# Moving the y additions and the finishing of layer norm between engines, with the router's weighing, two row stores and fillers

### What does this kernel compute?

```python
ada = (c @ w_ada[l] + b_ada[l])[:, None, :]
sh1, sc1, g1, sh2, sc2, g2 = jnp.split(ada, N_ADA, axis=-1)
h = x * (1.0 + sc1) + sh1
proj = h @ w_in[l]
...
for m, o in enumerate((o_a, o_b, o_c, o_d)):       # four attention mixers
    gate = jax.nn.sigmoid(h @ w_merge_gate[l, m])
    term = gate * (o.reshape(B, S, MIX_WIDTH) @ w_branch[l, m])
    mixed = term if mixed is None else mixed + term
y = mixed @ w_out[l]
x = _layer_norm(DN_ALPHA * x + g1 * y, ln1_g[l], ln1_b[l])
h2 = x * (1.0 + sc2) + sh2
y2 = _grouped_moe(h2, w_router, b_router, ...)      # 16 experts, two per token
x = _layer_norm(DN_ALPHA * x + g2 * y2, ln2_g[l], ln2_b[l])
...
def _layer_norm(x, g, b):
    mu = jnp.mean(xf, axis=-1, keepdims=True)
    var = jnp.mean(jnp.square(xf - mu), axis=-1, keepdims=True)
    return (xf - mu) * lax.rsqrt(var + LN_EPS) * g + b
```

### Which lines change?

Six things are changed together:

- The modulation rows are stored to memory from their transposed form (`ada_c`) with one element per descriptor; the two transposes on TensorE and the two copies on ScalarE are gone.
- At the end, y_low is multiplied by its weight on ScalarE and added on GpSimd, in place of one combined operation on VectorE; the additions stand ahead of GpSimd's gathers of y_high.
- The last operation of the second layer norm is split for tiles 0 to 2: scaling on ScalarE, addition on GpSimd. Tile 3 stays on VectorE.
- `weigh` is merged into `place`, so the weights of pair 0 are made before the copy of hT.
- `to_x1(t)` stands one tile later on GpSimd; three of the four are now ahead of the scatters, before it was two.
- More fillers (16, 6, 14, 38 and 9 become 20, 0, 20, 44 and 18), and ScalarE converts the first expert's up weights behind the loads of the scattered rows.

```diff
...
@@ -450,8 +450,8 @@
                     else:
                         chunk_load(j - CHN, m, step)
                     if not step and j == 4:
-                        sp.wait_ge(cond_rows, 1)
-                        sp.dma_start(ada_rows[0:3].rearrange("c (k p) -> (c k) p", p=P), stage[0:3 * KC, :]).then_inc(ada_out, 16)
+                        sp.wait_ge(ada2_r, 3)
+                        sp.dma_start(ada_rows[0:3].rearrange("c (k p) -> p c k", p=P), ada_c[:, 2:5, :], allow_slow_non_contiguous=True).then_inc(ada_out, 16)
                     if not step and j == 6:
                         sp.wait_ge(ada_out, 16)
                         for dst, src in ((sh2_row, ada_rows[1]), (sc2_row, ada_rows[2]),
@@ -496,8 +496,8 @@
             sp.wait_ge(logits_r, STEPS * MIXERS)
             sp.dma_start(w_o[:, 1], w_out[:, :, 512:1024]).then_inc(out_in[1], 16)
             sp.dma_start(bc[:, 0], ada_rows[0].partition_broadcast(P)).then_inc(g1_in, 16)
-            sp.wait_ge(cond_rows, 2)
-            sp.dma_start(ada_rows[3].rearrange("(k p) -> k p", p=P), stage[0:KC, :]).then_inc(late_out, 16)
+            sp.wait_ge(ada2_r, MIXERS)
+            sp.dma_start(ada_rows[3].rearrange("(k p) -> p k", p=P), ada_c[:, 5, :], allow_slow_non_contiguous=True).then_inc(late_out, 16)
             sp.wait_ge(pj_full, PJ_END)
             for row, name in enumerate(("ln1_g", "ln1_b")):
                 sp.dma_start(bc[:, 2 + row], a[name][0].partition_broadcast(P)).then_inc(post_in, 16)
@@ -727,8 +727,6 @@
                     mm.then_inc(qk_full, 1)
 
                 def turn(q):
-                    if q == 0 and isinstance(n, int) and n == MIXERS - 1:
-                        pe.wait_ge(cond_rows, 1)
                     pe.wait_ge(prob_r, STEPS * n + 2 * q + 2)
                     if q >= 1:
                         pe.wait_ge(probT_r, PSTEPS * n + q)
@@ -785,9 +783,7 @@
             mixer(0, indexer=True)
             with pe.Fori(1, 3) as n:
                 mixer(n)
-            pe.transpose(tr_ps[0][0:3 * KC, 0:P], ada_c[:, 2:5, :].rearrange("p c k -> p (c k)"), eye[:]).then_inc(cond_full, 1)
             mixer(3)
-            pe.transpose(tr_ps[0][0:KC, 0:P], ada_c[:, 5, :], eye[:]).then_inc(cond_full, 1)
 
             def out_proj(t, half):
 
@@ -801,8 +797,6 @@
 
             def turn_x1(t):
 
-                if t == 0:
-                    pe.wait_ge(cond_rows, 2)
                 pe.wait_ge(x1_r, t + 1)
                 if t:
                     pe.wait_ge(h2_ready, 2 * t)
@@ -850,11 +844,10 @@
 
             count(0)
             pe.wait_ge(pj_free[0], PJ_END // 2 + ST)
-            keep_busy(16)
+            keep_busy(20)
             turn_x1(ST - 1)
-            keep_busy(6)
             router(ST - 1)
-            keep_busy(14)
+            keep_busy(20)
             count(1)
             keep_busy(6)
 
@@ -959,9 +952,9 @@
                     for slot in range(2):
                         expert(slot, 2 * g + slot, g)
             with pe.Else():
-                keep_busy(38)
+                keep_busy(44)
                 sel_turn(0, 0)
-                for i in range(9):
+                for i in range(18):
                     pe.matmul(banks[4][:, 0:P], ones[:], ones[:], start=True, stop=True)
                 pe.wait_ge(hs_lo_r, 1)
                 sel_product(banks[2], 0, 0, 0, range(4), edge=True).then_inc(g_used, 1)
@@ -1070,12 +1063,7 @@
             mixer(0, indexer=True)
             with act.Fori(1, 3) as n:
                 mixer(n)
-            act.wait_ge(cond_full, 1)
-            act.activation(stage[0:3 * KC, :], tr_ps[0][0:3 * KC, 0:P], ACT.Copy).then_inc(cond_rows, 1)
             mixer(3, last=True)
-            act.wait_ge(cond_full, 2)
-            act.wait_ge(ada_out, 16)
-            act.activation(stage[0:KC, :], tr_ps[0][0:KC, 0:P], ACT.Copy).then_inc(cond_rows, 1)
 
             act.wait_ge(post_in, 16 * 6)
             for row in (2, 3):
@@ -1155,6 +1143,11 @@
                     w_high(1 - slot, e + 1, 0)
                 y_store(1 - slot, e - 1)
 
+            def scale_tile(t):
+                act.wait_ge(rstd_r, ST + t + 1)
+                act.wait_ge(norm_r, ST + t + 1)
+                act.activation(tokens[:, t, :], tokens[:, t, :], ACT.Copy, scale=rstd[:, t:t + 1]).then_inc(scaled_r, 1)
+
             act.wait_ge(most_r, 1)
             most_act = act.value_load(most_i[0:1, 0:1], min_val=0, max_val=S)
             with act.If(most_act > CAP):
@@ -1167,10 +1160,10 @@
                         act.activation(silu_t[:, f % 2, :], banks[2 * (f % 2)][:], ACT.Silu).then_inc(silu_r, 1)
             with act.Else():
                 w_high(0, 0, 0, edge=True)
-                w_high(0, 0, 1)
                 act.wait_ge(scattered, 16 * 2 * ST)
                 sel_load(0, 0)
                 sel_load(1, 1)
+                w_high(0, 0, 1)
                 h_sel(0, 0)
                 sel_load(0, 2)
                 silu_of(0)
@@ -1188,12 +1181,17 @@
                 w_high(1, E - 1, 2, (0, 1), edge=True)
                 hid_high(E - 1)
                 w_high(1, E - 1, 2, (2, 3), edge=True)
+                for t in range(ST):
+                    act.wait_ge(y_low_in[t], 16)
+                    act.activation(y_low[:, t, :], y_low[:, t, :], ACT.Copy, scale=wt[:, 0, t:t + 1]).then_inc(y_scaled, 1)
                 for h in range(2):
                     act.wait_ge(y_sel_r, 2 * (E - 1) + 1 + h)
                     cut = slice(512 * h, 512 * h + 512)
                     act.dma_start(y_rows[:, E - 1, cut], y_sel[:, 1, cut]).then_inc(y_out[1], 16)
                 for slot in range(2):
                     act.wait_ge(y_out[slot], 16 * (E // 2 + slot))
+                for t in range(ST - 1):
+                    scale_tile(t)
 
 
         @block.vector
@@ -1413,9 +1411,8 @@
                     dve.wait_ge(pj_free[half], PJ_END // 2 + 1 + t)
                     dve.scalar_tensor_tensor(out=tokens[:, t, span], in0=tokens[:, t, span], scalar=ALPHA,
                                              in1=gated[:, half, :], op0=ALU.mult, op1=ALU.add).then_inc(res_step, 1)
-                if 1 in halves:
-                    dve.wait_ge(res_step, 2 * t + 2)
-                    layer_norm(t, 0)
+                dve.wait_ge(res_step, 2 * t + 2)
+                layer_norm(t, 0)
 
             step = [0]
 
@@ -1499,7 +1496,8 @@
             def place(pair):
 
                 tiles = slice(PAIR * pair, PAIR * pair + PAIR)
-                biased = r["biased"][:, tiles, :]
+                score_r, biased, m_, comb = (r[k][:, tiles, :] for k in ("score", "biased", "m", "comb"))
+                top, inv = one["a"][:, tiles], one["b"][:, tiles]
                 dve.wait_ge(count_full, pair + 1)
                 if pair:
                     link(dve.tensor_reduce(most[:], sc_ps[1][:, ST * E:ST * E + E], AX_X, ALU.max))
@@ -1510,12 +1508,6 @@
                 of_chosen(slot_f, biased, tiles)
                 dve.tensor_copy(slot_i[:, 2 * PAIR * pair:2 * PAIR * (pair + 1)].rearrange("p (t c) -> p t c", c=2),
                                 slot_f[:, :, tiles].rearrange("p c t -> p t c")).then_inc(slots_r, 1)
-
-            def weigh(pair):
-
-                tiles = slice(PAIR * pair, PAIR * pair + PAIR)
-                score_r, m_, comb = (r[k][:, tiles, :] for k in ("score", "m", "comb"))
-                top, inv = one["a"][:, tiles], one["b"][:, tiles]
                 link(dve.tensor_tensor(comb, m_, score_r, ALU.mult))
                 link(dve.tensor_reduce(top, comb, AX_X, ALU.add))
                 link(dve.reciprocal(inv, top))
@@ -1536,10 +1528,8 @@
             place(0)
             dve.wait_ge(h2t_full, 2 * ST)
             dve.tensor_copy(hT[:, 4:8, (ST - 1) * P:S], tr_ps[1][:].rearrange("p (k n) -> p k n", k=4)).then_inc(h2_ready, 1)
-            weigh(0)
             choose(1)
             place(1)
-            weigh(1)
 
             def w_low(slot, e, which, us, edge=False):
 
@@ -1635,26 +1625,9 @@
                 w_low(1, E - 1, 2, (0, 1), edge=True)
                 hid_low(E - 1)
                 w_low(1, E - 1, 2, (2, 3), edge=True)
-                def add_low(t):
-                    dve.wait_ge(y_low_in[t], 16)
-                    dve.scalar_tensor_tensor(out=tokens[:, t, :], in0=y_low[:, t, :], scalar=wt[:, 0, t:t + 1],
-                                             in1=tokens[:, t, :], op0=ALU.mult, op1=ALU.add).then_inc(y_added, 1)
-
-                def finish(t):
-                    dve.wait_ge(rstd_r, ST + t + 1)
-                    dve.wait_ge(norm_r, ST + t + 1)
-                    parts = 2 if t == ST - 1 else 1
-                    for h in range(parts):
-                        cut = slice(D // parts * h, D // parts * (h + 1))
-                        dve.scalar_tensor_tensor(out=tokens[:, t, cut], in0=tokens[:, t, cut], scalar=rstd[:, t:t + 1],
```

(35 more changed lines are left out.)

### Where does the old version spend its time?

One profiled execution on the slowest core, in us unless ns is written; L12 is line 12 of the kernel. 1 busy time (PEld: TensorE's weight loads), 2 busy tenths in 40 slices (PEclk: granted clock), 3 DMA queues, 4 the chain that ended last, 5 costly groups with the idle time before them and its releaser, 6 DMA issues.

```text
span 950.1 us, 12260 instructions
## 1 busy us (share of the span) xinstructions
PE 871.8 (92%) x4355; PEld 684.5 (72%) x4355; DVE 639.0 (67%) x1002; ACT 449.2 (47%) x642; POOL 308.4 (32%) x179
## 2 busy tenths in 40 slices
PE   4599999999999999999999999699999999999940
PEld 4377777787778877787778456688888888888830
DVE  4637655385354834473474347769999999999958
ACT  1244554514463354523544011427886886876710
POOL 0425334453538635477444232440000000000034
PEclk9889999999999999999999999799999999999985
DMA  8935347244643555437645741949999999999753
GB/s 295 338 116 180 115 143 244 91 131 146 220 168 110 147 185 204 149 90 234 205 149 199 272 155 35 408 153 380 398 397 402 399 397 399 401 397 398 300 179 130
DMA packets 134981, 224.68 MB, mean 236 GB/s; under 512 B 8852, under 2 KB 70664, under 8 KB 134684
## 3 DMA queue, kind: packets, MB, share of 16 engines
q1 hardware_dynamic: 127884, 198.99, 59.7%
q10 hardware_dynamic: 4752, 16.78, 4.5%
q0 software_dynamic: 2304, 8.39, 2.4%
HBM read 209.16 MB, written 23.17 MB: 245 GB/s over the span
## 4 chain that ended last, share of the span: by engine, by line
PE 62%; DVE 15%; issue 10%; POOL 7%; SPq 3%; ACT 2%; DMA 1%; POOLq 0%; DVEq 0%; ACTq 0%
PE sc_both L902 6%; PE sc_both L904 6%; PE sc_both L903 6%; PE pj_both L798 6%; PE pj_both L656 4%; PE pj_both L658 4%; PE pj_both L657 4%; PE bank L934 3%; PE bank L935 3%; PE bank L936 3%; DVE arena L1293 2%; POOL arena L1704 2%; DVE best L1291 2%; DVE w_lo L1550 2%; POOL wlo L1681 2%
## 5 line engine op out<-in xcount | busy, mean ns | idle before, releaser
L1681 POOL TENSOR_TENSOR wlo<-arena,whi 128x1024 fp32r<-128x1024 f32 x64 | 154.0, 2410 | 232.0 <-ACT whi L995 217.2
L656 PE MATMUL pj_both<-h_hi,whi 128*128 128x512 f32 x448 | 180.1, 402 | 3.1 <-POOL wlo L1681 2.1
L658 PE MATMUL pj_both<-h_hi,wlo 128*128 128x512 f32 x448 | 174.8, 390 | 0.0
L657 PE MATMUL pj_both<-h_lo,whi 128*128 128x512 f32 x448 | 174.6, 390 | 0.0
L1550 DVE TENSOR_TENSOR w_lo<-arena,w_hi_u 128x1024 fp32r<-128x1024 f32 x96 | 120.9, 1307 | 1.8 <-ACT w_hi_u L1122 1.8
L1550 DVE TENSOR_TENSOR w_lo<-arena,w_hi_g 128x1024 fp32r<-128x1024 f32 x96 | 112.1, 1217 | 3.0 <-ACT w_hi_g L1122 3.0
L1782 POOL DMA_INDIRECT arena<-y_slots,slot_i x8 | 8.9, 1109 | 288.3 <-DMA y_slots<-soft 286.5
L656 PEld LDWEIGHTS pj_both<-h_hi,whi 128*128 128x128 f32 x448 | 84.1, 188 | 24.7 <-issue 6.6
L904 PE MATMUL sc_both<-w_lo,hs_hi 128*128 128x512 f32 x256 | 100.0, 391 | 0.0
L1122 ACT ACTIVATE w_hi_g<-arena 128x1024 fp32r<-128x1024 f32 x96 | 95.2, 1056 | 8.4 <-issue 8.4
L1122 ACT ACTIVATE w_hi_u<-arena 128x1024 fp32r<-128x1024 f32 x96 | 95.3, 1055 | 4.9 <-DVE soft L1570 3.4
(11 more groups left out here) (224 smaller groups left out, 1615.0 us busy)
## 6 DMA issues: line engine op xcount, KB each, us to landing
arena<-in_w_exp_gate SPq DMA_DIRECT2D x16, 2048.0 KB, 15.4
arena<-in_w_exp_up SPq DMA_DIRECT2D x16, 2048.0 KB, 16.4
arena<-in_w_exp_down SPq DMA_DIRECT2D x16, 2048.0 KB, 15.7
arena<-in_w_ada SPq DMA_DIRECT2D x48, 512.0 KB, 5.2
arena<-in_w_merge_gate SPq DMA_DIRECT2D x32, 512.0 KB, 3.8
arena<-in_w_in SPq DMA_DIRECT2D x28, 512.0 KB, 4.2
arena<-row_bias SPq DMA_DIRECT2D x16, 640.0 KB, 5.5
x_slots<-in_x SPq DMA_DIRECT2D x16, 512.0 KB, 5.0
```

Source lines behind the costliest of these rows:

```text
L656: pe.matmul(ps[:], whi[:, slot, k, :], h_hi[:, k, :], start=(k == 0), stop=False)
L657: pe.matmul(ps[:], whi[:, slot, k, :], h_lo[:, k, :], start=False, stop=False)
L658: mm = pe.matmul(ps[:], wlo[:, slot, k, :], h_hi[:, k, :], start=False, stop=(k == KC - 1))
L1681: pool.tensor_tensor(wlo[:, slot], raw[:, slot], whi[:, slot].bitcast(F32), ALU.subtract).then_inc(lo_r, 1)
```

### How fast was the old version?

| | before |
|---|---|
| median of 3 runs | 951.93 us |
| the profiled execution's own time | 951.93 us |
| its span | 950.1 us |
| PE busy | 871.8 us (92%) |
| VectorE (DVE) busy | 639.0 us (67%) |
| ScalarE (ACT) busy | 449.2 us (47%) |
| GpSimd (POOL) busy | 308.4 us (32%) |
| chain that ended last | PE 62%, DVE 15%, issue 10%, POOL 7%, SPq 3% |
| mean granted TensorE clock | 0.968 |

### What was expected?

It took TensorE to bound mixers and experts and VectorE the end, where GpSimd would take over; 951.9 + 10 (end) + 1.5 (router stretch, net) = 963.4 us, predicted as 963 us, range 957 to 969.

### What happened to the run time?

New time over old: 1.0163, so slower.

The kernel after takes 966.98 us (median of 4 runs, 966.43 to 968.58), against 951.18 us for the kernel before in the same comparison. The ratio is 1.0163, 95% interval 1.0139 to 1.0186. The profiled execution took 967.01 us.

The account below looks back on a forecast made before the run.

Parts of the forecast that it names:

- up to 2 us and a net 1.5 us for the whole stretch: Last router tile: copy of hT, fillers and GpSimd's addition cost time, fewer additions beside w_lo give some back; net +1.5 us.
- one addition now stands beside the last layer norm; up to 2 us again: Router stretch: one GpSimd addition falls beside VectorE's last layer norm, costing up to 2 us.
- The about 2 us that the prediction took off again: Ahead of the first expert: only one tile of GpSimd additions is left where four w_lo took 13.27 us.
- The longer fillers by up to 0.4 us: Router stretch: the larger number of fillers delays the copy of hT by up to 0.4 us.
- Weighing the first pair before the copy of hT delays that copy by about 1.1 us: Router stretch: making pair 0's weights first delays the copy of hT by about 1.1 us.
- I expect those to hide: Mixers and experts: two scattered stores replace two small transposes and hide behind TensorE, at no cost.
- The end, +10 us: Behind the last expert: GpSimd replaces VectorE as the limit; root(3) ends 8.5 us late, 10 us with drawn-out additions.
- The late gathers, +3.3 us in the sum: End: four y_low additions precede GpSimd's y_high gathers, which start near 923.3 us and not 920.10 us; +3.3 us.
- 6.5 us plus a surcharge: End: per tile, root 2.8, scaling 1.2 and addition 2.5 us, three times, plus additions drawn out by VectorE's work.
- the prediction's 5.25 us: End: VectorE's time for a tile, against which GpSimd's 6.5 us was set.
- root(0) at 932.0 us: End: starting point of the three GpSimd-paced tiles, from which root(3) was put near 954.7 us.
- TensorE sets the time in the experts: Mixers and experts: TensorE is the limit, so the change was expected to hide there.

### Why the number was right and most of its terms were not

- **That the kernel would be slower, 963 us in a range of 957 to 969.** It took 966.98 us, 15.8 us more than before. The direction and the range were right, but by luck in good part: they rest on errors of opposite sign. The end was put 6.8 us too high; the router stretch was put 5.7 us too low, and the mixers and the experts, at nothing, 2.7 and 2.0 us too low.
- **The main cause, for which the prediction had up to 2 us and a net 1.5 us for the whole stretch: GpSimd's order in the router stretch,** from the third tile's router product to the first expert's first product. The stretch grew by 7.20 us, from 41.58 to 48.78 us, nearly half of the 15.1 us of span. In the kernel after, GpSimd multiplies and adds the previous tile (`to_x1(t - 1)`) directly behind `root(t)`, at the very time at which VectorE finishes the layer norm of tile t; VectorE's operation took 3.35 us instead of 1.28 us and its small shift 2.31 us instead of 0.15 us. In the kernel before, `to_x1(t)` first waited for the step of ScalarE that writes the tile; that of tile 1 ran from 568.14 to 572.92 us, with VectorE idle. With GpSimd's order alone put back the kernel took 959.97 us, ratio 1.0088 (1.0056 to 1.0120) instead of 1.0163, and the stretch 42.76 us; with that order as the only change to the kernel before it took 956.70 us, ratio 1.0049 (1.0032 to 1.0066), its router stretch 4.3 us longer. The failed step is "one addition now stands beside the last layer norm; up to 2 us again": it counted one operation of GpSimd beside one of VectorE, where there were two beside two, at the last two tiles. At the last tile they cost 4.2 us; of the same at the tile before it 2.6 us are exposed as well, since VectorE's choice of the first pair stands ahead of the last residual. The about 2 us that the prediction took off again had the right size: with the order as the only change, 2.0 us of 6.4 us came back ahead of the first expert.
- **"The longer fillers by up to 0.4 us".** Mis-sized as well. No filler stands any more between the last transposes and the last tile's router product; TensorE idled 3.59 us, and the product took 3.60 us at a granted clock of 0.50 instead of 1.86 us at 1.00. With the numbers and places of the fillers alone put back the idle time was 0.54 us, the product 1.96 us, and the stretch 3.7 us shorter. This is largely made by the slow order: with the order put back too, the fillers were worth 0.6 us (42.76 to 42.19 us).
- **"Weighing the first pair before the copy of hT delays that copy by about 1.1 us".** The timelines have 1.0 us between the shift and the copy. How much of it reaches the first expert wasn't tried alone: with order and fillers put back, 0.6 us were left over the 41.58 us of before, for the weighing and the later up weights together, one trace each.
- **"I expect those to hide" of the two scattered stores.** Wrong. The first took 19.0 us to land and held up the weight chunk behind it (16.2 us against 4.0 us), for which ScalarE waited 4.7 us and TensorE, behind it, 3.5 us. The third router product started 2.68 us later. With whole-row stores put back it started at 589.34 us, as before (589.36 us), and the kernel's ratio was 1.0115. The five profiled kernels with scattered stores reach it at 590.84 to 593.77 us, the three without at 587.26 to 589.36 us. The spread of 2 to 3 us within each group goes with the granted clock in the mixers (0.96 from 500 to 548 us in the kernel before, 1.00 in the kernel with only the order changed), so 2.7 us is the size of one pair and not a sharp figure. Among kernels with the same clock there it is 3.6 to 4.8 us at 1.00 (590.84 to 592.04 against 587.26 us) and 4.4 us at 0.96 (593.77 against 589.36 us), which makes 2.7 us rather too small.
- **The end, +10 us.** It measured +3.2 us (33.70 to 36.94 us), and with the y_low additions and the finishing of the norm put back on VectorE it was 33.65 us. The mechanism was right: four additions run ahead of the y_high gathers, and GpSimd sets the pace afterwards. Two sizes were off. The late gathers, +3.3 us in the sum, were worth 0.1 us: they started 1.3 us later behind the last expert's output, and landed 1.2 us faster; beside them VectorE was idle, where before it was adding. The additions and the finishing weren't tried apart, so these shares are read from the timelines. And the pace cost 3.2 us, where the sum has the rest of its 10 us: from the end of one tile's root to the next it took 6.46, 6.17 and 5.19 us, a mean of 5.9 us and not 6.5 us plus a surcharge. Before it took 4.06, 5.29 and 5.27 us; the prediction's 5.25 us fits the last two. The additions were drawn out to 3.1 us as assumed, but the root's two small operations shrank from 2.8 us to 1.8 us for the middle tiles and 0.9 us for the last: the second took 0.57 us beside VectorE's statistics, and 1.46 us beside an operation with two tensor inputs. The sum also has a slip: root(0) at 932.0 us, three tiles of 6.5 us and a root of 2.8 us end at 954.3 us and not at 954.7 us.
- **"TensorE sets the time in the experts", no change there.** The stretch grew by 1.98 us. In the last expert's down product the first seven matmuls start 0.36 to 0.59 us apart and not 0.23 us: from VectorE's last `hid_lo` to its first multiplication of that expert's output it takes 7.3 us against 5.9 us. TensorE's granted clock is 0.50 there (922.26 to 924.26 us), and 1.00 in the same place of the kernel before. All the other kernels that were run have such a stretch at 0.50 to 0.56 there; the one with only GpSimd's order changed has 7.5 us too, so the stores, the fillers, the weighing and the moved end aren't needed for it. Whether it belongs to the change or the execution stays open, as only one trace of the kernel before is there.

### What carries over to other kernels?

Before an operation is given to GpSimd, or moved in its order, look at which two-input operation of VectorE runs at the moment at which it becomes ready, and at what waits for that one: the price was 4.2 us for a tile in a place where GpSimd itself had time to spare. A wait that looks like lost time (`to_x1(t)` held up by ScalarE) may be what keeps the two apart. And a total that comes out right shows nothing on its terms: mark the stages in both traces and compare them stretch by stretch.

### What was new on the hardware?

- A 128x1 operation of VectorE took 2.31 us instead of 0.15 us beside a 128x1024 addition of GpSimd: the wait is set by the other engine's operation, not by its own size.
- A 12 KB store in 4-byte elements took 19.0 us to land, and delayed a 512 KB load issued 5 us behind it from 4.0 us to 16.2 us.
- TensorE idled 4.33 us, transposed for 1.44 us and idled 3.59 us; the router product behind that took 3.60 us at a granted clock of 0.50. With fillers in place of most of the second gap (2.72 us of matmuls) the product took 1.96 us at a granted clock of 1.00, although the gap ahead of the transposes was 5.21 us.
- GpSimd's first indirect gather took 0.96 us with VectorE idle, and 1.99 to 2.01 us beside VectorE's two-input additions.
